# Queries and keys of the first block turned two heads at a time, two turns moved into the gates, and another order of the first loads

### Which function is being tuned?

```python
def first_stack(x, ...):                       # cut to what matters
    x = layer_norm(x, emb_ln_g, emb_ln_b)
    for l in range(2):
        x = norm(ALPHA * x + hybrid_mixer(x))  # then memory attention and a feed-forward
def hybrid_mixer(h, w_in, ...):
    z = h @ w_in
    a_q, a_k, a_v, b_q, b_k, b_v, c_dq, c_dkv, c_kr, gate_logits = split(z)
    ya = neighborhood_attention(a_q, a_k, a_v, rpb)           # 4 heads of 64
    yb = attention(rope(rms_norm(b_q)), rope(rms_norm(b_k)), b_v)  # 8 query heads of 64, 2 key heads
    yc = attention(q_full, k_full, vc)                        # 4 heads of 96 (64 + 32)
    g = sigmoid(gate_logits)
    merged = g[0] * (ya @ w_proj_a) + g[1] * (yb @ w_proj_b) + g[2] * (yc @ w_proj_c)
    return merged @ w_out
```

### What does the change do?

Heads are taken in units: six pairs of 64-wide heads (2 of the neighborhood heads, 4 of the grouped ones), side by side on 128 partitions, and four single heads of 96. A unit's queries and keys are turned together. Both heads of a grouped pair use one key head, which VectorE copies twice side by side (PAIR_KEYS); the second pair of a key head reuses the keys of the unit before, and turns queries alone. A layer has 10 turns instead of 16, 36 transposes instead of 64. The cut halves lie in the tiles of the cut weights of the way down (down_hi, down_lo). The first two units are turned in the middle of the last gate step's second tile, and cut by ScalarE ahead of that tile's gates. The low cut of the first merge step goes into rounds 6 and 10. At the start the two parameter rows go first on SyncE's queue, token tile 1 goes on it behind the first weight step, only the identity is awaited ahead of the first turn, and the other constants are loaded after the first roots.

```diff
+MIX_TURNS = (NA_HEADS + GQA_HEADS) // 2 + MLA_HEADS
 _qk = []
 for _name, _c in _heads:
-    _qk.append((_name, {"memory": 2 * _c, "mix2": _c // 2}.get(_name[0], _c)))
+    _qk.append((_name, {"memory": 2 * _c, "mix2": _c // 2, "mix": MIX_TURNS}[_name[0]]))
 QKTURN, _ = numbered(_qk)
...
-        QKH, QKL = (x[:, :, :].rearrange("p (b k j) n -> p b k (j n)", b=2, k=2) for x in (xh, xl))
+        QKH, QKL = (x[:, :, :].rearrange("p b (k n) -> p b k n", k=2) for x in (dh, dl))
...
+        PAIR_KEYS = U[:, :, 768:768 + GQA_KV * P]
...
-        def lag_of(heads):
-            return 1 if heads[0]["nk"] == 2 else 2
-        def qk_at(heads, h, k):
-            dk = slice(0, heads[h]["dk"])
-            return (dk, h % 2, k) if lag_of(heads) == 1 else (dk, h % 3 // 2, h % 3 % 2)
+        PAIRS = (NA_HEADS + GQA_HEADS) // 2
+        def unit_of(h):
+            return h // 2 if h < 2 * PAIRS else h - PAIRS
+        def unit_begun(a):
+            return None if a is None or (a < 2 * PAIRS and a % 2) else unit_of(a)
+        def unit_rows(u):
+            return P if u < PAIRS else 96
+        def unit_columns(u):
+            if u < 2:
+                return zc(AQ + u * P, P), zc(AK + u * P, P)
+            if u < PAIRS:
+                v = u - 2
+                q = zc(BQ + v * P, P)
+                return (q,) if v % 2 else (q, lambda t: PAIR_KEYS[:, t, v // 2 * P:(v // 2 + 1) * P])
+            h = u - PAIRS
+            return zc(QC + h * 96, 96), zc(KF + h * 96, 96)
+        def unit_at(u):
+            return slice(0, unit_rows(u)), u % 4 // 2, u % 2, slice(0, SEQ * len(unit_columns(u)))
+        def qk_at(h):
+            u = unit_of(h)
+            rows = slice(0, 96) if u >= PAIRS else slice(h % 2 * HD, h % 2 * HD + HD)
+            key = u - 1 if len(unit_columns(u)) == 1 else u
+            return (rows, u % 4 // 2, u % 2, slice(0, SEQ)), (rows, key % 4 // 2, key % 2, slice(SEQ, 2 * SEQ))
 
         def rounds(heads):
 
-            n, lag = len(heads), lag_of(heads)
+            n, lag = len(heads), 1 if heads[0]["nk"] == 2 else 2
...
+        def load_linear(name, w, c0, amid=None):
             v = w.rearrange("(k p) n -> p k n", p=P)
             n = dict(PHASES)[name]
             for s in range(STEP[name], STEP[name] + n):
                 load_step(s, [(raw_half(s, k // 4)[:, k % 4:k % 4 + 2, 0:WIDTH[s]], v[:, k:k + 2, c0:c0 + WIDTH[s]]) for k in range(0, KT, 2)])
                 c0 += WIDTH[s]
+                if amid is not None and s == STEP[name]:
+                    amid()
...
+        def load_tokens(eng, t):
+            eng.dma_start(U[:, t, :], A["x"][0, t * P:(t + 1) * P, :]).then_inc(s_x[t], 16)
         def sync_engine():
+            Y.dma_start(GR, A["emb_ln_g"].partition_broadcast(P)).then_inc(s_emb_rows, 16)
+            Y.dma_start(BR, A["emb_ln_b"].partition_broadcast(P)).then_inc(s_emb_rows, 16)
             for l in range(DEPTH):
-                load_linear(("in", l), A["w_in"][l], 0)
+                load_linear(("in", l), A["w_in"][l], 0, amid=(lambda: load_tokens(Y, 1)) if l == 0 else None)
...
-            load_small(s_const, ident[:, :], C["ident"])
-            load_rows(A["emb_ln_g"], A["emb_ln_b"])
-            load_small(s_const, cmask[:, :, :], C["causal"])
-            load_small(s_const, ropeb[:, :, :, :], C["rope_b"])
-            load_small(s_const, ropec[:, :, :, :], C["rope_c"])
-            load_small(s_const, iota[:, :], C["iota"])
+            load_small(s_ident, ident[:, :], C["ident"])
             load_small(s_crow, G[0:48, 0, 0:P], A["norm_g_2"].rearrange("l j (k p) -> (l j k) p", p=P))
             load_small(s_crow, G[48:52, 0, 0:P], A["mla_q_norm"].rearrange("l (k p) -> (l k) p", p=P))
             load_small(s_crow, G[52:54, 0, 0:P], A["mla_kv_norm"])
             load_small(s_crow, G[54:56, 0, 0:P], A["diff_subln_g_2"])
             Q.wait_ge(s_set, 2)
             root_norm("emb")
+            load_small(s_const, cmask[:, :, :], C["causal"])
+            load_small(s_const, ropeb[:, :, :, :], C["rope_b"])
+            load_small(s_const, ropec[:, :, :, :], C["rope_c"])
+            load_small(s_const, iota[:, :], C["iota"])
...
-        def multiply_all(name, groups=PLAIN, beside=(), first=0):
+        def multiply_all(name, groups=PLAIN, beside=(), first=0, amid=None):
             pieces = iter(beside)
-            for s in range(STEP[name] + first, STEP[name] + dict(PHASES)[name]):
-                multiply(s, groups)
+            end = STEP[name] + dict(PHASES)[name]
+            for s in range(STEP[name] + first, end):
+                if amid is None or s < end - 1:
+                    multiply(s, groups)
+                else:
+                    piece(s, 0, groups)
+                    piece(s, 1, groups, amid=halfway(amid))
...
+        def turn_unit(u):
+            b, dk = 6 + u % 2, unit_rows(u)
+            for j, x in enumerate(unit_columns(u)):
+                for t in range(NT):
+                    ins = T.transpose(bank[b][0:dk, (2 * j + t) * P:(2 * j + t + 1) * P], x(t), ident[:, :])
+            ins.then_inc(s_qkt, 1)
+        def turn_first(l):
+            T.wait_ge(s_ready, l + 1)
+            turn_unit(0)
+            turn_unit(1)
+        def turn_heads(name):
+            heads, h0, n0 = HEADS[name[0]], HEAD[name], MIX_TURNS * name[1]
             for i, (a, b_, c_, d_) in rounds(heads):
-                if a is not None:
-                    d = heads[a]
-                    for k in range(d["nk"]):
-                        b = 6 + (a + k) % 2
-                        n = n0 + a * d["nk"] + k
-                        at(T, s_qkl, n - 1 if a + k >= 2 else 0)
-                        if d["nk"] == 2 and a >= 1:
-                            T.wait_ge(s_qkl, n0 + 2 * a)
-                        dk = d["dk"]
-                        for j in range(2):
-                            for t in range(NT):
-                                ins = T.transpose(bank[b][0:dk, (2 * j + t) * P:(2 * j + t + 1) * P], (d["q"], d["k"])[j](t, k), ident[:, :])
-                        ins.then_inc(s_qkt, 1)
+                u = unit_begun(a)
+                if u is not None and u >= 2:
+                    T.wait_ge(s_qkl, n0 + u - 1)
+                    turn_unit(u)
...
-                    T.wait_ge(s_qkl, n0 + (b_ + 1) * d["nk"])
+                    T.wait_ge(s_qkl, n0 + unit_of(b_) + 1)
                     if b_ >= 2:
                         T.wait_ge(s_ex, h0 + b_ - 1)
                         T.wait_ge(s_max, h0 + b_ - 1)
+                    q, kk = ([m[x] for m in (QKH, QKL)] for x in qk_at(b_))
                     for t in range(NT):
-                        for k in range(d["nk"]):
-                            x = qk_at(heads, b_, k)
-                            q, kk = ([m[x][:, c0:c0 + SEQ] for m in (QKH, QKL)] for c0 in (0, SEQ))
-                            ins = three(halves(b)[:, t, :], q, kk, t, k == 0, k == d["nk"] - 1)
+                        ins = three(halves(b)[:, t, :], q, kk, t, True, True)
...
-            T.wait_ge(s_const, 80)
+            T.wait_ge(s_ident, 16)
             turn_residual("emb", 0)
-            T.wait_ge(s_crow, 64)
-            T.transpose(bank[0][:, 0:56], G[0:56, 0, 0:P], ident[0:56, 0:56]).then_inc(s_cols_t, 1)
             for l in range(DEPTH):
                 tensor_in(l, "emb" if l == 0 else ("ln2", 0))
-                multiply_all(("gate", l), beside=tensor_prepare_1(l))
-                T.wait_ge(s_ready, l + 1)
+                multiply_all(("gate", l), beside=tensor_prepare_1(l), amid=lambda: turn_first(l))
...
+                pairs = PAIR_KEYS[:, t, :].rearrange("p (h a d) -> p h a d", a=2, d=HD)
+                i = V.tensor_copy(pairs, heads3(Z[:, t, :], BK, GQA_KV).unsqueeze(2).to_broadcast([P, GQA_KV, 2, HD]))
...
-                if a is not None and lag == 2:
-                    cut_low(a)
-                next(pieces, None)
-            for _ in pieces:
-                pass
+                if unit_begun(a) is not None:
+                    cut_low(unit_begun(a))
+                if i in (6, 10):
+                    lo_cut(STEP["merge", name[1]], ((i - 6) // 4,))
...
-                    V.wait_ge(s_cols_t, 1)
-                    settle(V.tensor_copy(cols[:, :], bank[0][:, 0:56]))
-                    for l in range(DEPTH):
-                        own = cols[:, ROW_OWN + l:ROW_OWN + l + 1]
-                        settle(V.tensor_scalar(own, own, 1.0 - lambda_init(l), None, ALU.mult))
+                    lo_cut(1)
+            lo_tile("emb", 1)
+            V.wait_ge(s_cols_t, 1)
+            settle(V.tensor_copy(cols[:, :], bank[0][:, 0:56]))
             for l in range(DEPTH):
-                vector_open("emb" if l == 0 else ("ln2", 0))
+                own = cols[:, ROW_OWN + l:ROW_OWN + l + 1]
+                settle(V.tensor_scalar(own, own, 1.0 - lambda_init(l), None, ALU.mult))
+            for l in range(DEPTH):
+                if l > 0:
```

(84 more changed lines are left out.)

### What did one profiled run look like?

The page is one execution under the profiler, slowest core; times in us unless marked ns, Lnnn a source line. Parts: engine busy times, 40 slices in busy tenths (PEclk is TensorE's granted clock), DMA queues, the critical chain, the costliest instruction groups (busy, mean ns, idle before and its releaser), DMA issues.

```text
span 3031.3 us, 36147 instructions
## 1 busy us (share of the span) xinstructions
PE 2906.1 (96%) x13789; PEld 2396.8 (79%) x13789; DVE 2056.0 (68%) x2735; ACT 1552.6 (51%) x1921; POOL 129.5 (4%) x139
## 2 busy tenths in 40 slices
PE   6999999899998999999999989999999999999999
PEld 5787778777777888888888868877778788777787
DVE  5758554557756989888998964577754544777644
ACT  2443434335433777777777744445543534355543
POOL 2100000020000000000000000010000000100000
PEclk9969999999999999999999989999999999999999
DMA  7405445363354999999999946453455566344453
GB/s 213 162 34 176 162 157 195 138 188 112 139 177 169 362 347 369 357 332 337 376 355 340 341 152 194 167 172 122 143 172 186 181 194 208 124 143 139 156 191 125
DMA packets 302403, 629.46 MB, mean 208 GB/s; under 512 B 19768, under 2 KB 136560, under 8 KB 302224
## 3 DMA queue, kind: packets, MB, share of 16 engines
q1 hardware_dynamic: 281952, 553.52, 52.2%
q10 hardware_dynamic: 15248, 58.72, 5.6%
q0 software_dynamic: 5024, 14.82, 2.2%
HBM read 625.94 MB, written 1.05 MB: 207 GB/s over the span
## 4 chain that ended last, share of the span: by engine, by line
PE 82%; DVE 10%; ACT 3%; DMA 2%; issue 1%; POOL 0%; SPq 0%; ACTq 0%; DVEq 0%; POOLq 0%
PE bank L611 21%; PE bank L613 21%; PE bank L612 21%; PE bank L782 9%; DVE w_lo L1273 5%; ACT w_hi L2140 2%; DMA raw_gu<-in_w_in 2%; PE bank L742 1%; PE bank L1027 1%; PE bank L935 1%; PE bank L944 1%; PE bank L793 1%; PE bank L1047 1%; PE bank L722 1%; PE bank L714 1%
## 5 line engine op out<-in xcount | busy, mean ns | idle before, releaser
L611 PE MATMUL bank<-w_hi,xT_hi 128*128 128x512 f32 (+2 forms) x2544 | 1004.8, 395 | 56.2 <-DVE w_lo L1273 19.6
L613 PE MATMUL bank<-w_hi,xT_lo 128*128 128x512 f32 (+2 forms) x2544 | 982.1, 386 | 0.0
L612 PE MATMUL bank<-w_lo,xT_hi 128*128 128x512 f32 (+2 forms) x2544 | 981.1, 386 | 0.0
L1273 DVE TENSOR_TENSOR w_lo<-raw_gu,w_hi 128x2048 fp32r<-128x2048 f32 (+2 forms) x238 | 531.8, 2261 | 191.7 <-ACT w_hi L2140 190.4
L611 PEld LDWEIGHTS bank<-w_hi,xT_hi 128*128 128x128 f32 x2544 | 481.9, 189 | 166.4 <-issue 31.4
L2140 ACT CAST w_hi<-raw_gu 128x2048 fp32r<-128x2048 f32 (+2 forms) x238 | 442.5, 1888 | 332.2 <-DMA raw_gu<-in_w_in 128.3
L613 PEld LDWEIGHTS bank<-w_hi,xT_lo 128*128 128x128 f32 x2544 | 480.8, 189 | 98.0
L612 PEld LDWEIGHTS bank<-w_lo,xT_hi 128*128 128x128 f32 x2544 | 482.6, 190 | 89.9 <-issue 1.0
L1759 DVE TENSOR_TENSOR down_lo<-raw_down,down_hi 128x2048 fp32r<-128x2048 f32 x55 | 126.1, 2293 | 311.7 <-ACT down_hi L2339 311.7
L2339 ACT CAST down_hi<-raw_down 128x2048 fp32r<-128x2048 f32 x55 | 104.9, 1907 | 242.3 <-PE bank L782 242.3
L1815 DVE TENSOR_TENSOR w_lo<-gates,w_hi 128x1024 fp32r<-128x1024 f32 (+1 forms) x150 | 168.6, 1167 | 0.9 <-DVE row_params L1864 0.6
(11 more groups left out here) (351 smaller groups left out, 4005.0 us busy)
## 6 DMA issues: line engine op xcount, KB each, us to landing
raw_gu<-in_w_in SPq DMA_DIRECT2D x152, 512.0 KB, 4.5
raw_down<-in_ffn_w_down ACTq DMA_DIRECT2D x55, 1024.0 KB, 4.9
raw_gu<-in_moe_w_gu SPq DMA_DIRECT2D x90, 512.0 KB, 7.5
gates<-in_moe_w_gu SPq DMA_DIRECT2D x82, 512.0 KB, 7.0
raw_gu<-in_ffn_w_gate SPq DMA_DIRECT2D x82, 512.0 KB, 4.5
raw_gu<-in_ffn_w_up SPq DMA_DIRECT2D x82, 512.0 KB, 5.7
gates<-in_moe_w_down SPq DMA_DIRECT2D x66, 512.0 KB, 6.0
raw_gu<-in_moe_w_down SPq DMA_DIRECT2D x48, 512.0 KB, 6.3
```

Of the source, the lines that this page charges most:

```text
L611: T.matmul(acc, ah[:, tok], bh, start=start, stop=False)
L612: T.matmul(acc, ah[:, tok], bl, start=False, stop=False)
L613: return T.matmul(acc, al[:, tok], bh, start=False, stop=stop)
L1273: V.tensor_tensor(wl[:, par, 4 * u:4 * u + 4, 0:width], raw_half(s, u)[:, :, 0:width], wh[:, par, 4 * u:4 * u + 4, 0:width].bitcast(F32), ...
```

### How long did it take before?

| what | value |
| --- | --- |
| time, median of 3 | 3012.16 us (3005.68 to 3057.56) |
| time of the profiled execution | 3032.62 us |
| span of the profiled execution | 3031.3 us |
| TensorE matmul busy | 2906.1 us (96%) |
| VectorE busy | 2056.0 us (68%) |
| ScalarE busy | 1552.6 us (51%) |
| mean granted TensorE clock | 0.981 of full speed |
| slice of 1/40 of the span with the lowest granted clock | the third (about 152 to 227 us), 0.6 |

### What was expected?

The prediction took TensorE as the limit and summed 6.4 + 3.5 + 4 - 2 + 3 = 15 us saved; with a small part for a clock cure it forecast 2994 us, range 2964 to 3018.

### Faster or slower?

The edit cost 0.69% of the run time.

The changed kernel takes 3040.61 us (median of 20 executions, 3033.51 to 3046.98) against 3014.59 us of the kernel before (20 executions); the ratio is 1.0069, 95% interval 1.0049 to 1.0090. The ratio leaves out disturbed executions of the kernel before (one took 4187.07 us), which its median holds. The change made the kernel slower by 0.7%, clear of noise, though TensorE does 56 matmuls fewer.

What follows compares the result with a forecast made beforehand.

Steps and rivals of the forecast that it cites:

- The fuller entry: Start of layer 0's attention: TensorE better occupied might keep the full clock, 57 us shrinking to 31; 4 chances in 10.
- the waits of 2.0 us a layer: Turns waiting for low halves in each layer: turning two units amid the last gates' products removes them, 4 us in all.
- the low clock in layer 0: First block's attention, first layer: TensorE busy throughout at clock 0.50, 0.230 us a matmul, against 1.00 in layer 1.
- The slower end: Attention rounds of layer 1: stalled rounds and a fall to half clock, plus 26 us against 15, about 3026 us.
- the moved low cuts: Merge step's low cuts, 2.29 us each, moved into the rounds; in the slower case they stall them.
- The sum of 15 us: Whole kernel: transposes 6.4 and 3.5 us, waits 4, give-back 2, start 3, netting 15 us saved.
- the cost of the pair copies: VectorE in the rounds: 2 us given back for both layers, covering these copies and the low cuts moved there.
- all 28: Transposes removed per layer, on TensorE's path: about 6.4 us saved in layer 0, 3.5 us in layer 1.
- The start: Kernel start: TensorE's wait until 15.15 us for the last constant no longer gates it; 3 us counted.

### Why was the prediction wrong?

**The main cause.** Turning two heads at a time takes TensorE's work out of the first rounds of the attention stage of each layer. A turn is the group of transposes that turns a head's (or a pair's) queries and keys; the next products wait until VectorE has made the low halves of what was turned. With single heads there is a turn between the first two scores and another that waits for low halves, and the pauses are 1.06 and 0.89 us; with pairs there is one of 1.96 us ahead of the first turn of softmax weights. In layer 1 the granted clock falls from 1.00 to 0.50 in that pause, in layer 0 in the next one, of 0.62 us, two microseconds later. It stays at 0.50 through the rounds of the 64-wide heads in both layers. The stage takes 62.71 and 63.46 us so. With 16 transposes a layer put back into the first rounds, their results unread, it takes 43.42 us in both, the clock stays at 1.00, and the kernel takes 3000.14 instead of 3040.61 us.

**"The fuller entry" was emptier.** This is the step that failed. The forecast counted the waits of 2.0 us a layer, in which turns waited for low halves, as saved, took the entry of the stage to be better occupied for it, and put nothing into its sum for a clock that falls. Those waits went, but TensorE then waits for the exponentials of the first head, which nothing in the change makes shorter: maximum, subtraction and exponentials follow the scores as before. Its idle time ahead of the first turn of softmax weights was 1.06 + 0.89 = 1.95 us and is 1.96 us, with less work around it. In the last 3.8 us ahead of that turn in layer 1 TensorE was busy 2.91 us before and 1.84 us now; in 149.4 to 156 us of layer 0, 4.64 and 4.01 us. The question to ask was what TensorE does while the first softmax runs; single heads had two more turns there.

**The state of the kernel before was read from one profile.** The forecast took the low clock in layer 0 as given, and the change as what might cure it, with 4 chances in 10. Of 52 executions of the kernel before that ran beside the experiments only 14 show the lower mean clock (3027 to 3053 us); 38 run at 3003 to 3020 us, by their mean clock (0.986 to 0.991) with little or nothing in this stage left to cure. The profiled execution took 3032.62 us against a median of 3012.16: that gap of 20 us was the sign that the profile showed a rarer case than the times did. A stage that falls costs 72.90 against 46.83 us.

**The slower end was named, and left outside the range.** The forecast gave the case that layer 1 falls as layer 0 had, with no chance of its own, for which it blamed the moved low cuts. It put it at about 3026 us, while its range ended at 3018; its own figures, 3012 - 15 + 26, give 3023. The fall came, in both layers by the profile, and all 20 executions have a mean clock of 0.971 to 0.976. The low cuts had no part: with the same first turns amid the gates and the same later low cuts, but single heads, the kernel took 3007.90 us. Against the usual case of before the stage loses (62.71 + 63.46) - 2 x 46.9 = 32.4 us. The medians differ by 26.0 us only because that of before holds executions of both kinds; its 12 faster ones of 20 have a median of 3009.8 us, and the changed kernel is 30.8 us above that.

**The sum of 15 us was too large for the usual case and too small for the low clock.** With 16 unread transposes a layer put back the changed kernel is 10.3 us faster than the usual executions of the kernel before (3000.14 against 3010.4, the median of 15 of the 23 beside it). Two layers give 2 x (46.9 - 43.42) = 7.0 us of it. Of the 7.0, the first turns amid the gates give 2 x 1.75 = 3.5 (45.14 and 45.13 us of stage with them alone), where the forecast had 4. The other 3.5 is for 12 transposes fewer a layer, not 28, with the cost of the pair copies in it; what all 28 are worth at the full clock wasn't measured, because without work in their place the clock falls. The forecast had priced those of layer 0 at the low clock, 6.4 us, which isn't the usual case. At that clock layer 0 gained more than was forecast for it: 72.90 - 62.71 = 10.2 us, against 6.4 + 2 - 1 = 7.4.

**The start.** It was put at 3 us, and the first product came 2.5 us sooner (15.86 against 18.32 us). In the two profiles that gain is gone when the first gates end (149.66 and 149.67 us for ScalarE's last reading of them). In 50 to 100 us of the changed kernel TensorE was busy 44.06 us at a clock of 0.93, against 47.04 us at 1.00, with one wait of 5.9 us that ended 4.2 us after a load of weights of 11.10 us (46.88 to 57.98 us). That point lies at 142 to 150 us in the five profiles with the new order of loads and at 150 to 156 us in the three with the old one, so some gain is likely, but the order of loads wasn't run by itself.

**A page on this.** The Trainium skill, "TensorE: Matmul & The Clock Gate", Part 1, says that the activity gate has been seen at two ratios only, half and full. The traces agree: in both stages the windows of 5 us stand at 0.50 or at 1.00, but for those in which the clock changes. The same part of the Trainium skill says that one kernel shows a different number of slow matmuls at its start from run to run. No run here was read for that; what differs here from run to run is the mean clock of the unchanged kernel, 0.986 to 0.991 in 38 executions and 0.973 to 0.983 in 14.

**What stays open.** Whether the chip let go of the clock for the smaller amount of work or for the longer single pause isn't settled, since the work put back shortened the pause as well. Nor is it settled why the kernel before falls in some executions only. That the clock falls in each of the other executions at the same place is argued from their mean clock; one profile of each kernel shows the place.

### What carries over to other kernels?

Work that looks like overhead in the rows between two dense stages may be what holds TensorE's clock. Here the 28 transposes removed a layer were worth 3.5 us at the full clock by the forecast's estimate (28 x 0.125 us), and the lost clock cost 19 to 20 us a layer (62.71 and 63.46 against 43.42 us of stage with 16 of them put back unread). Before work is taken out of a hand-over, write down what TensorE does while the first result of the next stage is under way, and if a pause is left, fill it with products that nobody reads and measure again: 17 such products a layer at the entry took 41.4 us off the changed kernel. When the times of a kernel lie in two groups, look at the granted clock of many executions before a profile of one is taken for the baseline.

### What did the runs show of the hardware?

- At 0.50 the rounds kept TensorE busy in every window (5.00 of each 5 us from 160 to 200 us in the changed kernel) and the clock did not come back. With 17 unread products of 128x512 put in one piece into the middle of the stage (172.5 to 178.8 us) it came back: 0.50 in 174 to 177 us, 0.99 in 177 to 180 us. Otherwise it came back after the first 96-wide heads had been turned (755.37 us): 0.79 in 762 to 765 us, then 1.00.
- The rounds of 64-wide heads held 1.00 in every profile in which they still had it 7 us into the stage, or got it back. In 3 us of such rounds the changed kernel with the products in one piece does 25 matmuls at 1.00 (180 to 183 us), and the changed kernel 14 at 0.50 (756 to 759 us), busy 3.00 us in both. So the stage showed two lasting states, and in these runs the first 7 us of it chose between them unless dense work was put in later.
- With transposes added the clock held here as it did with products added: 43.42 us of stage with 16 unread transposes a layer, 44.1 us with 17 unread products.
